# Linear-attention loop: GpSimd instead of VectorE subtracts the rounded words of the second tile of each prefix pair

**Profiler page.** The page is one execution under the profiler, slowest core; times in us unless marked ns, Lnnn a source line. Parts: engine busy times, 40 slices in busy tenths (PEclk is TensorE's granted clock), DMA queues, the critical chain, the costliest instruction groups (busy, mean ns, idle before and its releaser), DMA issues. The chain is left out here.

```text
span 394.1 us, 7039 instructions; the slowest of 8 cores (389.5 to 394.1 us)
## 1 busy us (share of the span) xinstructions
PE 363.2 (92%) x2828; PEld 349.8 (89%) x2828; DVE 273.9 (69%) x473; ACT 214.5 (54%) x383; POOL 31.4 (8%) x57
## 2 busy tenths in 40 slices
PE   2989999997899999999999999999697999979992
PEld 2989999987899999999999999999687899966881
DVE  2667998755978767785876768778465877527456
ACT  3477898734654454445445465364758777315301
POOL 8500000025300000000000000000120000000002
PEclk9999999999999999999999999999999999999898
DMA  7888760015030020303002032423087686700002
GB/s 196 230 262 274 247 198 2 0 35 189 5 107 2 3 106 2 108 0 108 2 7 102 2 106 74 142 91 124 0 294 240 226 308 169 261 0 2 0 0 106
DMA packets 7105, 42.66 MB, mean 108 GB/s; under 512 B 913, under 2 KB 1186, under 8 KB 2594
## 3 DMA queue, kind: packets, MB, share of 16 engines
q1 hardware_dynamic: 6642, 41.18, 32.3%
q10 hardware_dynamic: 432, 1.05, 0.7%
HBM read 41.18 MB, written 1.05 MB: 107 GB/s over the span
## 5 line engine op out<-in xcount | busy, mean ns | idle before, releaser
L825 ACT ACTIVATE beta<-zs 128x512 f32<-128x512 f32 x32 | 19.2, 598 | 57.9 <-PE zs L1092 55.3
L971 DVE TENSOR_TENSOR wT_lo<-tb,wT_hi 128x512 fp32r<-128x512 f32 x32 | 22.1, 691 | 31.3 <-ACT wT_hi L854 30.9
L961 DVE TENSOR_TENSOR_SCAN prod<-keep,carry 128x256 f32<-128x256 f32 x56 | 38.9, 736 | 0.0
L854 ACT ACTIVATE wT_hi<-tb 128x512 fp32r<-128x512 f32 x32 | 19.2, 598 | 31.5 <-PE tb L1102 31.3
L1487 PE MATMUL mt<-kd_hi,x_hi 128*128 128x256 f32 x112 | 31.6, 282 | 2.8 <-DVE kd_lo L1370 1.8
L1076 PE MATMUL k_ps<-wvka_hi,x_hi 128*128 128x272 f32 x112 | 33.4, 298 | 0.3 <-PEq L91 0.3
L1076 PE MATMUL k_ps<-wvka_lo,x_hi 128*128 128x272 f32 x112 | 32.4, 289 | 0.0
L1076 PE MATMUL k_ps<-wvka_hi,x_lo 128*128 128x272 f32 x112 | 32.3, 288 | 0.0
L1076 PE MATMUL kt_ps<-x_hi,wk_hi 128*128 128x256 f32 x112 | 32.2, 287 | 0.0
L1076 PE MATMUL v_ps<-wvka_hi,x_hi 128*128 128x256 f32 x112 | 32.0, 286 | 0.0
L1076 PE MATMUL kt_ps<-x_lo,wk_hi 128*128 128x256 f32 x112 | 31.8, 284 | 0.0
(11 more groups left out here) (323 smaller groups left out, 1233.5 us busy)
## 6 DMA issues: line engine op xcount, KB each, us to landing
x_raw<-in_xT SPq DMA_DIRECT2D x7, 1024.0 KB, 5.8
x_raw<-in_x_pre SPq DMA_DIRECT2D x7, 1024.0 KB, 6.8
x_raw<-in_w_gate SPq DMA_DIRECT2D x4, 1024.0 KB, 5.6
wo_raw<-in_w_out SPq DMA_DIRECT2D x4, 1024.0 KB, 10.2
x_raw<-in_w_vka SPq DMA_DIRECT2D x2, 1056.0 KB, 6.8
x_raw<-in_x_gk SPq DMA_DIRECT2D x4, 512.0 KB, 7.5
x_raw<-in_w_own SPq DMA_DIRECT2D x2, 1024.0 KB, 9.9
x_raw<-in_w_gv SPq DMA_DIRECT2D x2, 1024.0 KB, 8.5
```

The lines of the kernel that those rows point to most:

```text
L825: nc.scalar.activation(beta[:, s], z, ACT.Sigmoid, scale=SCALE)
L854: nc.scalar.activation(wT[0][:, n % 2], tb[:, :].rearrange("p (i t q) -> p i t q", i=2, t=TILES), ACT.Copy).then_inc(wt_rounded, 1)
L961: last = nc.vector.tensor_tensor_scan(prod[:, s, t, 0:OWN][:, ::-1], k, k, 1.0 if j == 0 else before[:, t, :], ALU.mult, ALU.bypass)
L971: nc.vector.tensor_tensor(wT[1][:, n % 2], tb[:, :].rearrange("p (i t q) -> p i t q", i=2, t=TILES), wT[0][:, n % 2].bitcast(F32), ALU.sub ...
```

**Timings so far.**

- time, median of 3 runs: 395.68 us (395.56 to 396.58)
- the profiled execution's own time: 395.8 us
- its span, slowest core (all cores): 394.1 us (389.5 to 394.1)
- PE busy: 363.2 us (92%)
- DVE busy: 273.9 us (69%)
- ACT busy: 214.5 us (54%)
- POOL busy: 31.4 us (8%)

**Task.**

```python
proj = x @ w_in                    # GLA: q(256) k(256) v(512) gate(512) low-rank decay(16)
log_a = log_sigmoid(ga @ w_a2 + b_a) / 16
# per chunk of 64 tokens, G = cumsum(log_a):
S = exp(G_last) * S + (k * exp(G_last - G))^T v
o = q exp(G) S + causal part inside the chunk
o_gla = o * rsqrt(mean(o^2) + eps) * norm_w
...
y = concat(o_gla*silu(gg), o_sb*silu(sg), o_mem*silu(mg)) @ w_out
out = LayerNorm(ALPHA * x + y)
```

**Change tried.** The subtraction `x_lo = x_raw - x_hi` of the second tile (`i = 1`) of pairs 1 to 6 moves from VectorE's program to GpSimd's, and counts on a semaphore of its own. The first tiles and both tiles of pair 0 stay on VectorE. The waits of the loads and of the outer products are adapted.

```diff
         @block.sync
             for p in range(NPRE):
                 if p >= 2:
-                    sp.wait_ge(x_split, 2 * (p - 1))
+                    sp.wait_ge(x_split, p)
+                    if p > 2:
+                        sp.wait_ge(second_split, p - 2)
...
-            sp.wait_ge(x_split, 2 * (NPRE - 1))
+            sp.wait_ge(x_split, NPRE)
+            sp.wait_ge(second_split, NPRE - 2)
             sp.dma_start(wv_raw[1], ins["w_gv"][1]).then_inc(wv_loaded, 16)
...
         @block.gpsimd
             pool.wait_ge(low_copied, KC // 2 - 1)
+            for p in range(1, NPRE):
+                pool.wait_ge(x_rounded, 2 * p)
+                nc.gpsimd.tensor_tensor(x_lo[:, p % 2, 1], x_raw[p % 2][:, 1], x_hi[:, p % 2, 1].bitcast(F32), ALU.subtract
+                                        ).then_inc(second_split, 1)
+            pool.wait_ge(second_split, NPRE - 1)
...
         @block.vector
             split_la(2)
-            split_x(1, 1)
             gate_ahead(GLA_H, o_sb[:, 0::2, :].rearrange("p c (s t) -> p s c t", t=P))
...
                     split_kd(p + 1)
-                    split_x(p + 1, 1)
...
         @block.tensor
             def outer(p, i, ks):
-                pe.wait_ge(x_split, 2 * p + i + 1)
+                if p and i:
+                    pe.wait_ge(second_split, p)
+                else:
+                    pe.wait_ge(x_split, p + 2 - (p == 0 and i == 0))
                 pe.wait_ge(kd_split, p + 1)
```

More of the change, by code:

```diff
@@ L1212, in gla_prefix @@
             "cum_ready", "dec_done", "kd_done", "kd_rounded", "kd_split"))
-        x_rounded, x_split, m_done = sem("xn_rounded"), sem("xn_split"), sem("gm_done")
+        x_rounded, x_split, second_split, m_done = sem("xn_rounded"), sem("xn_split"), sem("xn_second_split"), sem("gm_done")
         mt_taken = [sem("mt_taken_act"), sem("mt_taken_dve")]
```

**After the run.** The kernel needs nearly the same time, 0.28% more.

The changed kernel takes 397.89 us (median of 22 executions, 396.38 to 409.39) where the kernel before took 396.42 us beside it. The ratio is 1.0028, with a 95% interval of 1.0015 to 1.0041: it is slower by 1.1 us (0.6 to 1.6). That is clear of the noise; the ratio itself is just under 0.3%, its interval reaches beyond. In some executions of either kernel the cores of one die run at a lower clock, and ratios here leave these out. The 1.1 us are worked out from the ratio, not from the two medians.

The account below looks back on a forecast made before the run. The prediction took TensorE as the limit in the linear-attention loop. A gain of 0.7 us and a loss of 1.0 us summed to +0.3 us; it forecast 395.9 us, range 394.9 to 397.7.

Parts of the forecast that it names:

- Its own sum, +0.3 us: Linear-attention loop: a gain of 0.7 us and a loss of 1.0 us sum to +0.3 us, so nothing measurable.
- VectorE is no bottleneck: In the loop from about 294 to 345 us TensorE is the limit; six VectorE subtractions of 1.23 us move off.
- the gain is 0.7 us at most: VectorE gets free 0.7 us sooner at pair 2's keys, taking away both TensorE stops: 0.25 + 0.43 us.
- two stops of TensorE, of 0.25 and 0.43 us: TensorE idles 0.25 us before pair 2's outer product and 0.43 us before pair 3's sums; both should vanish.
- A GpSimd subtraction takes 2.36 us, 1.1 us more than VectorE's: Second-tile subtractions of 128x1024 in the loop: each word comes 1.1 us later, unless it starts earlier.
- TensorE doesn't feel the late low words of the second tile directly: In the loop TensorE wants the second tile three to four us after ScalarE has rounded it.
- TensorE then loses about 1 us over the last two pairs: Loads of pairs 5 and 6 start about 1.1 us later, first-tile rounding moves back 0.5 to 1.1 us.
- The strongest way to the other side: GpSimd and VectorE slow each other to 3.5 us; loads 2.3 us later, two or three pairs pay; 398.5 us.

**Why the prediction was right, and where it was mis-sized.**

The prediction was 395.9 us, between 394.9 and 397.7, from a time before of 395.68 us; by the measured ratio that time becomes 396.8 us. (Its own sum, +0.3 us, gives 396.0; the 0.1 us changes nothing.)

**The main cause.** The kernel is slower by 1.1 us (ratio 1.0028, 1.0015 to 1.0041) because the subtraction that frees a buffer of x ends later on GpSimd, so the load into that buffer, that of the pair after next, starts 1.28 us later. On cores where a load takes longer than the time that is left for it, ScalarE and after it TensorE wait for it. With the loads of pairs 4 to 6 delayed by about 1.3 us in the old kernel, and nothing on GpSimd in the loop, the ratio was 1.0025 (1.0006 to 1.0045). With GpSimd's work kept and a third buffer, so that the load needn't wait for it, the ratio was 0.9985 (0.9962 to 1.0008) and no core waited for a load in the pairs that the change touches.

**VectorE is no bottleneck, and the gain is 0.7 us at most, as two stops of TensorE, of 0.25 and 0.43 us, go away: right in size, not in its parts.** The keys of pair 2 came 6.69 us after those of pair 1 instead of 7.33, 0.65 us sooner. On cores without a wait for a load the loop (from the low words of pair 1's keys to the first copy behind the last outer product) took 40.85 us instead of 41.5. With GpSimd taking pair 1's subtraction alone this gain was there in full in the loop, though not visible in the whole time (ratio 1.0004, 0.9987 to 1.0021), and with pairs 2 to 6 alone it was gone. The other five subtractions taken off VectorE gained nothing.
That the size came out is partly luck. Only the first stop, of 0.25 us, went away; the second shrank from 0.43 to 0.28 us. But a stop costs more than the idle time in its row, because that time is counted from the recorded end of the matmul before: matmuls that start every 0.12 us are each recorded with 0.28 us. The stop of 0.25 us had 0.53 us between two starts (310.63 and 311.16), the one of 0.43 us had 0.70 us (313.70 and 314.40), and the one of 0.28 us had 0.57 us (314.87 and 315.44). Against a spacing of 0.12 us TensorE lost 0.99 us before and 0.45 us after: 0.54 of the 0.65 us.

**A GpSimd subtraction takes 2.36 us, 1.1 us more than VectorE's: right.** The row behind this figure is an addition of that size in the last stage of the old kernel. The subtraction took 2.41 us, except the first at 3.03 us, which stood behind a VectorE instruction. The load of pair 6 started 2.56 us after the rounding instead of 1.28.
GPSIMD Engine Reference of the Trainium skill, section 3.1, has a two-input GpSimd operation 1.96 times as long as VectorE's at 2048 fp32 elements. The trace agrees, with 2.41 against 1.23 us (1.96 times) at 1024 elements.

**TensorE doesn't feel the late low words of the second tile directly: right.** In the changed kernel no wait of TensorE on any core ends on a second tile's subtraction. But it was close at the last pair. On core 3 GpSimd ended that tile at 341.17 us, and TensorE began it at about 341.5 us (an estimate: 24 matmuls 0.117 us apart, the last of which started at 344.20), which leaves 0.3 us; on the slowest core, which had waited for its loads, 0.9 us were left.

**"TensorE then loses about 1 us over the last two pairs", so +0.3 us and nothing measurable: mis-sized.** The way of the cost was foreseen: a later load, a wait of ScalarE, a stop of TensorE. The term was worked out on one core, whose only wait was for the load of pair 6, and it named the loads of pairs 5 and 6, not that of pair 4. ScalarE had 7.26 us between the start of a load and its first use (319.36 to 326.62 us in the old kernel); the change left 6.08 us (load of pair 4 at 314.83, ScalarE ready for it at 320.91). At pair 6 it was less, 6.50 us before and 5.22 us after (326.19 to 332.69, 329.76 to 334.98). The loads of x took 4.7 to 7.3 us in the later part of the loop in both traces, differently on each core. So the old margin held nearly all of them for pairs 4 and 5, and the new one doesn't hold the slow ones: on the slowest core ScalarE waited 1.15 us at pair 4 as well, not only 1.90 us at pair 6, and TensorE stopped for 1.06 and 1.19 us on that account, 2.25 us in all, where the prediction had about 1. The kernel's time is that of its slowest core. In the one profiled execution of each kernel the mean of the eight loops stayed at 41.6 us, gain and cost in balance, while the longest went from 41.92 to 43.54 us. The sign of the sum and the range were right; "nothing measurable" was not: +0.3 us was forecast, +1.1 us (0.6 to 1.6) measured.

**The strongest way to the other side** had the two engines slow each other down to 3.5 us for a subtraction, load waits that grow with every pair, and 398.5 us in all. The first half happens: VectorE instructions stood behind GpSimd's for up to 1.4 us, and GpSimd's first subtraction took 3.03 us. It cost the change nothing that the loop shows: with the third buffer the collisions stayed and the loop was 40.85 to 40.90 us on every core, as long as on the cores that waited for no load when GpSimd took pair 1's subtraction alone (40.84 to 40.88 us). It depends on which instructions meet: with GpSimd taking the first tiles instead, the collisions made the kernel slower by 1.26% (ratio 1.0126, 1.0102 to 1.0150) without a wait for a load. The second half doesn't happen on the slowest core: a wait at pair 4 moves the first use of pair 5 back too, so that pair 5's load has time enough, and the wait returns only at pair 6.

**What to carry to other kernels.**

When an operation moves to a slower engine, ask besides who reads its result also whose buffer its end sets free: here the reader never waited, though it had only about 0.3 us to spare at the last pair, while the load behind the release came up to 1.9 us late. Compare the time between a load's start and its first use with the slowest load on any core, not with the median, since one slow core makes the time. What GpSimd's work costs VectorE depends on which VectorE instruction falls beside it, so look at the timeline of both before placing it.

**What the runs showed of the hardware.**

**In these traces GpSimd and VectorE excluded each other for whole instructions where VectorE had two operands in SBUF.** The timelines of GpSimd and VectorE in the changed kernel, core 2:

```profile
319.18 2.41 POOL L1265 TENSOR_TENSOR x_lo<-x_raw,x_hi 128x1024 fp32r<-128x1024 f32 x1 [4.43 <-ACT x_hi L1307]
320.95 0.69 DVE L1364 SCALAR_TENSOR_TENSOR la<-logit,soft 128x512 f32<-128x512 f32 x1 [2.07 <-ACT soft L1282]
...
334.12 2.40 POOL L1265 TENSOR_TENSOR x_lo<-x_raw,x_hi 128x1024 fp32r<-128x1024 f32 x1 [4.43 <-ACT x_hi L1307]
335.02 2.57 DVE L1426 TENSOR_TENSOR x_lo<-gate,x_hi 128x1024 fp32r<-128x1024 f32 x1 [1.21 <-ACT x_hi L1344]
```

The same subtraction of `gate` in the kernel before, core 0, with GpSimd idle:

```profile
332.93 1.22 DVE L1420 TENSOR_TENSOR x_lo<-gate,x_hi 128x1024 fp32r<-128x1024 f32 x1
```

It takes 2.57 us instead of 1.22 and ends 1.07 us after GpSimd does. The record counts the wait as busy time; these 1.35 us, and two subtractions of `wk_lo` that took 3.73 us instead of 2.35 us, make 2.7 of the 3.1 us by which VectorE's busy time fell less than 7.4 us. `la`, which reads one operand from PSUM (`logit`) and one from SBUF, takes its 0.69 us inside a GpSimd instruction. In the other order GpSimd waits, with VectorE unhurt:

```profile
299.52 1.22 DVE L1384 TENSOR_TENSOR x_lo<-x_raw,x_hi 128x1024 fp32r<-128x1024 f32 x1
299.97 3.03 POOL L1265 TENSOR_TENSOR x_lo<-x_raw,x_hi 128x1024 fp32r<-128x1024 f32 x1 [8.98 <-ACT x_hi L1307]
```

SBUF — State Buffer of the Trainium skill, section "Who interferes with whom", states that a VectorE instruction with two SBUF inputs contends with a GpSimd instruction that reads SBUF, that whichever issues first blocks the other fully, and that one with at most one SBUF input doesn't contend outside VectorE's two-port modes. These rows agree: 2.57 against 1.22 us, 3.03 against 2.41 us, and 0.69 us unchanged.

**A load of 1 MB (a pair of x tiles) took 4.6 to 7.5 us in this loop, and which cores were slow changed.** In the kernel before the slowest loads of x in the later part of the loop took 5.7 us on core 1 and 7.3 us on core 7; with the third buffer core 1 had 7.0 to 7.5 us. What makes a core's loads slow in an execution stays open; no run here was made for it.
